# A two-layer hybrid decoder on eight cores: the low parts of the weights made by VectorE alone

### Which function is being tuned?

```python
# D_MODEL 1024, SEQ 512, D_FF 2816, all float32
def reference(x, ...):
    for layer in range(2):
        h = rms_norm(x, norm_g[layer])
        if layer == 0:   # 1024 -> 5632 columns: chunked gating | dilated attention, 3 groups x 8 heads x 64
            x = x + mixer_ab(h, ab_w_in, ..., ab_w_out)
        else:            # 1024 -> 2560 columns: GLU, causal conv w=31, LayerNorm, silu | gated conv w=3
            x = x + mixer_cd(h, cd_w_in, ..., cd_w_out)
        h = rms_norm(x, ffn_norm_g[layer])
        x = x + (silu(h @ w_gate) * (h @ w_up)) @ w_down
    return x
```

### What does the change do?

VectorE writes all columns of w_lo, with one instruction for each chunk of 2048, and for the two chunks by halves with two of 1024: the first half where its quarter was, the second behind the two halves of gained(). In the first eight pieces it writes 512 columns instead of 320. GpSimd keeps the rotations, the gating and the taps. One semaphore, w_lo_ready, stands in the place of lo_dve and lo_pool.

```diff
@@ -470,8 +470,7 @@
             def chunk(c):
                 old = before_in_slot(c)
                 if old is not None and old < SPLIT_CHUNKS:
-                    sp.wait_ge(lo_dve, split_count(old))
-                    sp.wait_ge(lo_pool, split_count(old))
+                    sp.wait_ge(w_lo_ready, split_count(old))
                 elif old is not None:
                     sp.wait_ge(*used(old))
                 elif SPARE.get(c) == 0:
...
@@ -525,11 +523,6 @@
             return z[:, k % 4 * W:(k % 4 + 1) * W]
-        def lo_columns(n, c=None):
-
-
-            return n // 4 if c in BY_HALVES else n * 5 // 8
-
         @block.gpsimd
         def _(pool):
             steps = [0]
...
@@ -539,18 +532,6 @@
                 steps[0] += 1
                 ins.then_inc(pstep, 1)
                 pool.wait_ge(pstep, steps[0])
-
-            def split_lo(c):
-                n = chunk_size(c)
-                at = lo_columns(n, c)
-                if c in BY_HALVES:
-                    z, cut = columns(c, at, n // 2)
-                    pool.wait_ge(half_hi, BY_HALVES.index(c) + 1)
-                    pool.tensor_tensor(cut(w_lo), z, cut(w_hi).bitcast(F32), ALU.subtract)
-                    at = n // 2
-                z, cut = columns(c, at, n)
-                pool.wait_ge(hi_ready, split_count(c))
-                pool.tensor_tensor(cut(w_lo), z, cut(w_hi).bitcast(F32), ALU.subtract).then_inc(lo_pool, 1)
             def rotate(t):
...
@@ -576,18 +557,7 @@
             pool.wait_ge(vecs_loaded, 16)
             pool.tensor_tensor(q_gain[:], vecs[:, V_QG:V_QG + 3], vecs[:, V_KG:V_KG + 3], ALU.mult).then_inc(pads_zero, 1)
-            m = lo_columns(W)
-            for k in range(KD):
-                c = k // 4
-                pool.wait_ge(hi_ready, k + 1)
-                hi, lo = (first_piece(z[:, c % SPLITS, :], k)[:, m:W] for z in (w_hi, w_lo))
-                pool.tensor_tensor(lo, first_piece(raw(c), k)[:, m:W], hi.bitcast(F32), ALU.subtract).then_inc(lo_pool, 1)
             for t in range(len(TILES)):
-                b, kind, g, a = TILES[t]
-                if first_of_block(t):
-                    split_lo(2 * b + 2)
-                if last_of_block(t):
-                    split_lo(2 * b + 3)
                 if t - 1 in KQ_TILES:
                     rotate(t - 1)
                 if t == 3:
...
@@ -601,8 +571,6 @@
                         pool.wait_ge(ln_done, a + 1)
                         step(pool.tensor_tensor(vg[0:Q, a, :], vg[0:Q, a, :], rows[0:Q, 0, :], ALU.mult))
                         pool.tensor_tensor(vg[0:Q, a, :], vg[0:Q, a, :], rows[0:Q, 1, :], ALU.add).then_inc(vln_ready, 1)
-            for c in range(C_OUT + 2, SPLIT_CHUNKS):
-                split_lo(c)
             pool.wait_ge(cT_ready, 1)
             for n, (i, e) in enumerate(POOL_TAPS):
...
@@ -833,8 +801,7 @@
         @block.tensor
         def _(pe):
             def split_ready(c):
-                pe.wait_ge(lo_dve, split_count(c))
-                pe.wait_ge(lo_pool, split_count(c))
+                pe.wait_ge(w_lo_ready, split_count(c))
             def passes(o, x_hi, x_lo, hi, lo, first, last):
...
@@ -1285,12 +1250,15 @@
             def split_lo(c):
                 n = chunk_size(c)
-                z, cut = columns(c, 0, lo_columns(n, c))
-                if c in BY_HALVES:
-                    v.wait_ge(half_hi, BY_HALVES.index(c) + 1)
-                else:
-                    v.wait_ge(hi_ready, split_count(c))
-                v.tensor_tensor(cut(w_lo), z, cut(w_hi).bitcast(F32), ALU.subtract).then_inc(lo_dve, 1)
+                z, cut = columns(c, n // 2 if c in BY_HALVES else 0, n)
+                v.wait_ge(hi_ready, split_count(c))
+                v.tensor_tensor(cut(w_lo), z, cut(w_hi).bitcast(F32), ALU.subtract).then_inc(w_lo_ready, 1)
+
+            def split_lo_first_half(c):
+
+                z, cut = columns(c, 0, chunk_size(c) // 2)
+                v.wait_ge(half_hi, BY_HALVES.index(c) + 1)
+                v.tensor_tensor(cut(w_lo), z, cut(w_hi).bitcast(F32), ALU.subtract)
             def normalise_kq(t):
...
@@ -1324,8 +1291,8 @@
                     .then_inc(xl_ready, 1)
                 c = k // 4
                 v.wait_ge(hi_ready, k + 1)
-                hi, lo = (first_piece(z[:, c % SPLITS, :], k)[:, 0:m] for z in (w_hi, w_lo))
-                v.tensor_tensor(lo, first_piece(raw(c), k)[:, 0:m], hi.bitcast(F32), ALU.subtract).then_inc(lo_dve, 1)
+                hi, lo = (first_piece(z[:, c % SPLITS, :], k) for z in (w_hi, w_lo))
+                v.tensor_tensor(lo, first_piece(raw(c), k), hi.bitcast(F32), ALU.subtract).then_inc(w_lo_ready, 1)
             for k in range(KD):
                 v.wait_ge(sq_ready, k + 1)
                 if k == 0:
...
@@ -1398,7 +1365,6 @@
             v.wait_ge(amask_loaded, 16)
-            v.wait_ge(lo_pool, split_count(C_OUT - 1))
             for hd in range(HEADS):
                 v.wait_ge(scores_done, hd + 1)
                 if hd >= 2:
...
@@ -1437,11 +1403,11 @@
                             .then_inc(xTl, 1)
                 add(0)
-                split_lo(ahead_c)
+                split_lo_first_half(ahead_c)
                 gained(0)
                 add(1)
                 gained(1)
-                for c in range(ahead_c + 1, ahead_c + 3):
+                for c in range(ahead_c, ahead_c + 3):
                     split_lo(c)
                 v.wait_ge(ss_ready, which + 1)
                 link(v.tensor_scalar(st_m[0:Q, 0:1], ssum[0:Q, which:which + 1], 1 / D, EPS, ALU.mult, ALU.add))
```

More of the change, by code:

```diff
@@ L315, in build @@
                                      "gmlp_loaded", "amask_loaded", "xres_loaded", "stored"))
-        hi_ready, lo_dve, lo_pool, chunk_done = sem("hi_ready"), sem("lo_dve"), sem("lo_pool"), sem("chunk_done")
+        hi_ready, w_lo_ready, chunk_done = sem("hi_ready"), sem("w_lo_ready"), sem("chunk_done")
         half_hi, row_used, last_row_loaded = sem("half_hi"), sem("row_used"), sem("last_row_loaded")
@@ L483, in chunk @@
                     sp.wait_ge(*used(C_OUT - 2 + half))
-                    sp.wait_ge(lo_dve, split_count(C_OUT + 1 - half))
-                    sp.wait_ge(lo_pool, split_count(C_OUT + 1 - half))
+                    sp.wait_ge(w_lo_ready, split_count(C_OUT + 1 - half))
                 elif raw_slot(c) in (RING + 4, RING + 5):
@@ L903, in project_first @@
                     pe.matmul(ps[:, bank_of(a), :], of_tokens(xg_lo[:, 0, :], kind, g, a), hi, start=False, stop=False)
-                pe.wait_ge(lo_dve, 1)
-                pe.wait_ge(lo_pool, 1)
+                pe.wait_ge(w_lo_ready, 1)
                 for a in range(tiles):
@@ L909, in project_first @@
                     pe.wait_ge(xl_ready, k + 1)
-                    pe.wait_ge(lo_dve, k + 1)
-                    pe.wait_ge(lo_pool, k + 1)
+                    pe.wait_ge(w_lo_ready, k + 1)
                     for a in range(tiles):
```

### What does the profiler show before the change?

One profiled execution on the slowest core, in us unless ns is written; L12 is line 12 of the kernel. 1 busy time (PEld: TensorE's weight loads), 2 busy tenths in 40 slices (PEclk: granted clock), 3 DMA queues, 4 the chain that ended last, 5 costly groups with the idle time before them and its releaser, 6 DMA issues.

```text
span 449.9 us, 5599 instructions; the slowest of 8 cores (429.0 to 449.9 us)
## 1 busy us (share of the span) xinstructions
PE 423.9 (94%) x2119; PEld 292.4 (65%) x2119; DVE 266.8 (59%) x437; ACT 194.0 (43%) x196; POOL 245.1 (54%) x162
## 2 busy tenths in 40 slices
PE   5999999997998897999999999999889899999997
PEld 4999976995996666667666666766555463333332
DVE  1674224999958999244699888877895822100000
ACT  3673256126117171756686767766661020010100
POOL 2335156848637777452479999999965900000000
PEclk9799999999899896999999999999998868888888
DMA  7999945622223994499999999999999999988910
GB/s 164 297 283 358 331 176 194 217 87 95 93 95 102 328 350 154 164 310 313 307 306 312 318 337 295 315 330 336 342 335 304 334 343 347 347 299 251 331 74 23
DMA packets 21161, 115.87 MB, mean 258 GB/s; under 512 B 2288, under 2 KB 5200, under 8 KB 8976
## 3 DMA queue, kind: packets, MB, share of 16 engines
q1 hardware_dynamic: 20848, 115.13, 78.3%
q10 hardware_dynamic: 288, 0.39, 0.3%
HBM read 115.25 MB, written 0.26 MB: 257 GB/s over the span
## 4 chain that ended last, share of the span: by engine, by line
PE 74%; DVE 18%; POOL 2%; issue 2%; DMA 2%; ACT 1%; SPq 0%; DVEq 0%; ACTq 0%
PE ps L1125 18%; PE ps L841 17%; PE ps L843 15%; PE ps L842 15%; DVE w_lo L1293 6%; PE ps L857 3%; POOL taps_pool L611 2%; DMA ring<-w_all 2%; PE ps L959 1%; PE ps L963 1%; DVE kn L1308 1%; PE ps L972 1%; DVE st_y L1284 1%; ACT w_hi L640 1%; DVE st_m L1301 1%
## 5 line engine op out<-in xcount | busy, mean ns | idle before, releaser
L553 POOL TENSOR_TENSOR w_lo<-ring,w_hi 128x768 fp32r<-128x768 f32 (+1 forms) x43 | 113.6, 2657 | 56.8 <-ACT w_hi L640 56.3
L1293 DVE TENSOR_TENSOR w_lo<-ring,w_hi 128x1280 fp32r<-128x1280 f32 (+1 forms) x43 | 84.9, 1981 | 39.3 <-ACT w_hi L640 39.2
L841 PE MATMUL ps<-w_hi,xg 128*128 128x512 f32 (+1 forms) x204 | 85.9, 421 | 10.2 <-DVE w_lo L1293 6.8
L640 ACT ACTIVATE w_hi<-ring 128x2048 fp32r<-128x2048 f32 (+1 forms) x43 | 80.6, 1875 | 34.1 <-PE ps L843 33.0
L843 PE MATMUL ps<-w_lo,xg 128*128 128x512 f32 (+1 forms) x204 | 82.7, 406 | 0.0
L842 PE MATMUL ps<-w_hi,xg 128*128 128x512 f32 (+1 forms) x204 | 82.6, 405 | 0.0
L841 PEld LDWEIGHTS ps<-w_hi,xg 128*128 128x128 f32 (+1 forms) x204 | 52.9, 259 | 16.9 <-issue 12.4
L843 PEld LDWEIGHTS ps<-w_lo,xg 128*128 128x128 f32 (+1 forms) x204 | 52.8, 259 | 5.4
L842 PEld LDWEIGHTS ps<-w_hi,xg 128*128 128x128 f32 (+1 forms) x204 | 53.1, 260 | 4.8
L841 PE MATMUL ps<-w_hi,xT_hi 128*96 128x512 f32 (+1 forms) x120 | 47.6, 396 | 4.6 <-DVE w_lo L1293 2.1
L553 POOL TENSOR_TENSOR w_lo<-extra,w_hi 128x768 fp32r<-128x768 f32 x16 | 47.7, 3009 | 2.6 <-ACT w_hi L640 2.6
(11 more groups left out here) (205 smaller groups left out, 620.0 us busy)
## 6 DMA issues: line engine op xcount, KB each, us to landing
ring<-w_all SPq DMA_DIRECT2D x56, 1024.0 KB, 8.1
extra<-w_all SPq DMA_DIRECT2D x31, 1024.0 KB, 8.1
w_raw<-w_all SPq DMA_DIRECT2D x6, 1024.0 KB, 16.2
ring<-w_all SPq DMA_DIRECT2D x6, 768.0 KB, 13.0
xT<-xT_d SPq DMA_DIRECT2D x8, 256.0 KB, 8.8
ring<-w_all SPq DMA_DIRECT2D x8, 256.0 KB, 9.8
xg_raw<-w_all SPq DMA_DIRECT2D x2, 1024.0 KB, 9.7
extra<-w_all SPq DMA_DIRECT2D x2, 768.0 KB, 12.3
```

The costliest lines, as they stand in the source:

```text
L553: pool.tensor_tensor(cut(w_lo), z, cut(w_hi).bitcast(F32), ALU.subtract).then_inc(lo_pool, 1)
L640: act.activation(cut(w_hi), z, ACT.Copy).then_inc(hi_ready, 1)
L841: pe.matmul(o, x_hi, hi, start=first, stop=False)
L1293: v.tensor_tensor(cut(w_lo), z, cut(w_hi).bitcast(F32), ALU.subtract).then_inc(lo_dve, 1)
```

### What were the times without the change?

| | |
|---|---|
| time, median of 3 | 437.71 us (436.82 to 437.99) |
| profiled execution, slowest core (7) | span 449.9 us |
| the same execution, core 2 | span 431.5 us, mean granted clock 0.975 |
| busy, slowest core | PE 423.9 us, DVE 266.8, ACT 194.0, POOL 245.1 |
| w_lo of ring chunks, GpSimd | 43 instructions, 113.6 us, mean 2657 ns |
| w_lo of ring chunks, VectorE | 43 instructions, 84.9 us, mean 1981 ns |
| read from HBM by a core | 115.25 MB |

### What was predicted before the run?

The prediction took GpSimd's share to pace the first FFN and the weight stream to limit the end. Gains of 3 to 4 us late and 1 us early, against stalls, were netted to about 4.5 us: 433 us, range 427 to 439 us.

### Faster or slower?

Change in run time: -2.5%.

The changed kernel takes 427.10 us at the median against 437.71 us, a ratio of 0.9752 (95% interval 0.9716 to 0.9789), so it is 10.6 us faster. Run again on another chip it takes 425.83 us against 437.94 us, a ratio of 0.9718 (0.9678 to 0.9758). In some profiled executions, that of before among them, the cores of one die run at a lower granted clock and take longer; stages are then read on the other die, and kernels that show such a die in every execution are compared on cores 0 to 3.

What follows compares the result with a forecast made beforehand.

Steps and rivals of the forecast that it cites:

- the prices of the splits: VectorE alone costs about 1.03 ns per column, so a 2048-column split takes about 2.3 us, 0.8 us sooner than GpSimd.
- the limit late in the kernel: At the end of the kernel the weights set the end: the chain holds 23.7 us of DMA there.
- the gain before the attention: Before 185 us: splits of 2.89 us fall to 2.3, those of 1.49 rise to 2.3, rotations stop queuing; 1 us gained.
- gaps in the weight stream late in the kernel: Late in the kernel, only gaps in the weight stream can be given back, taken as 3 to 4 us.
- The sum itself: Whole kernel: 3 to 4 us late and 1 us early, against stalls at the chunks by halves; net about 4.5 us.
- a stall of about 1.5 us at each of the two chunks split by halves: At both chunks by halves, the second half waits behind VectorE's gains: about 1.5 us each, partly hidden under the stream.
- The first FFN's pace: First FFN: GpSimd paces chunks at about 3.06 us; TensorE needs 2.8 us, so 0.27 us less over some 33 chunks.
- The way to the other side: q/k stage: 0.8 us more per undisturbed split over 7 splits, DMA giving nothing back, near 443 us; chance of slower 0.15.

### Why was the prediction wrong in size?

Forecast was 433 us, 4.7 us faster, with 427 to 439 us as the range; measured were 427.10 us, 10.6 us faster, inside the range at its very edge and more than twice the forecast gain. The direction held, and so did the prices of the splits and the limit late in the kernel; the gain before the attention was mis-sized. The main cause of the gain: GpSimd's subtracts stopped VectorE's operations, short ones above all, and without them the stages up to the attention's last head are about 8 us shorter.

**The term that failed: 1 us of gain before the attention.** Measured were about 8 us: the attention's last head is done at 204.9 us instead of 212.7 (213.6 over all eight cores). With VectorE alone only up to the second chunk of the attention's output projection, and the old shares behind, the kernel took 0.9765 of the time before, nearly the whole 0.9752 of the change. On cores 0 to 3 of one chip that kernel took 423.8 us against 434.6. The forecast added up the splits on the chain (2.89 us falls to 2.3, 1.49 rises to 2.3) and found them nearly to cancel. It had seen that the engines delay each other, but looked for the delay only in the splits. On core 2 the 25 splits up to the attention's end in fact cost VectorE 12.8 us more (44.8 to 57.6), and the 174 short operations beside them, which the sum left out, gave 13.1 back (50.9 to 37.8): the normalisation of q and k is a chain of dependent 8-column VectorE operations of 0.17 us each, and when GpSimd began a 768-column subtract, the next one took 1.71 us. One such chain, from the start of the split to that of kn, took 9.5 us before and 5.7 us after. VectorE is therefore no less busy; what became shorter, on the same core, is the time for which TensorE stands still (11.9 to 6.4 us up to the end of the q/k stage) and TensorE's own work there (147.1 to 141.6 us). How much of this is due to the short operations, and how much to chunks that no longer wait for two engines, no run separates; the full GpSimd queue explains 2.9 us at most.

The forecast also held that only gaps in the weight stream late in the kernel could be given back, 3 to 4 us. There were gaps early as well: from 110 to 160 us the DMA engines are busy for 0.56 of the time, and the 8 us won there move the whole rest of the stream forward (with VectorE alone only up to that point, the store of the output is issued 7.0 us earlier).

**The sum itself.** 3 to 4 us late and 1 us early make 4 to 5 us before any stall is taken off. The forecast named a stall of about 1.5 us at each of the two chunks split by halves and still came to 4.5, so it gave the stalls no weight. That slip was luck: with the stalls taken off, the forecast would have lain still further from the 10.6 us measured.

**The main cause, shown.** GpSimd's reading subtracts and VectorE's two-input operations take turns. With GpSimd doing a subtract of no use beside each split, its result awaited by nobody, the kernel took 465.50 us, 5.6% more than before the change, and a 2.29 us split became 3.55 us. With memsets of about the same length in its place the splits stayed at 2.29 us and cores 0 to 3 took 423.1 us, against 434.6 before the change on the same chip: 11.5 us gained, where the change itself gained these cores 13.5 on another chip. With 256 columns left to GpSimd, they took 2.58 us beside VectorE's 2.03 us, and 0.73 us at best.

The Trainium skill, SBUF — State Buffer, section "Who interferes with whom", states that a VectorE instruction with two SBUF inputs contends with a GpSimd instruction that reads SBUF, "not with one that only writes it". The trace agrees: 3.55 us beside the subtract, 2.29 beside the memset. The same section calls the pair of ports that the two engines share "an exclusive lock" and says that the order of issue decides who blocks. The trace agrees: GpSimd's 256 columns, begun 0.04 us behind VectorE's split of 2.03 us, took 2.58 us.

**Terms that held.** 2048 columns on VectorE alone take 2.29 us (forecast 2.3). The first FFN's pace fell from 3.06 to about 2.8 us per chunk, and the stretch from the attention's end into layer 1's input projection from 125.0 to 120.2 us, where 3 to 4 us of gaps in the weight stream, less some stall, had been forecast. That the stream sets the end fits the runs: the last stretch took 91 to 94 us in every kernel tried, whether its start came at 324 us or at 368, and the chain ends in a load of 24 to 27 us. It is not the only limit: on three cores whose clock was 0.81 there, the same stretch took 108.3 us in the kernel before.

**A term that was sized well and then left out.** The two chunks split by halves were said to stall 1.5 us each, partly hidden. TensorE waits 1.42 us for the second half at each. In a kernel that leaves GpSimd its part of them (and 1/8 of the others) TensorE stands still for 0.8 us in that stretch where the changed kernel has 4.6, so with the small waits around them they cost about 2 us each. That kernel was level with the changed one on the same chip (0.9695 and 0.9718 of before): it loses 2.5 us before the attention ends, and of the 4.3 us that it wins on the changed kernel in that stretch (115.9 us against 120.2) 2 to 3 are given back in the last one. So the stalls are in part hidden under the stream, as forecast.

**The way to the other side** (0.8 us more for each undisturbed split on VectorE, 443 us) did not come: VectorE was busy 44.5 of 50 us in the q/k stage against 42.3 before, but the stage ended sooner, since the short operations were no longer stopped.

Open: what the change is worth in the late part alone. With VectorE alone only behind the second chunk of the attention's output projection, the slowest core took 441.70 us against 440.94 us, but cores 0 to 3 took 430.2 against 434.6, so about 4 us on the cores that kept their clock; why cores 4 to 7 ran at a clock of about 0.94 in every execution of that kernel is not known. Also open is how the 2.9 us at the attention's end, by which the kernel with the memsets trails the changed one, divide between the full GpSimd queue and a load (of xnat, the residual input) that comes later in that kernel.

### What carries over to other kernels?

Before work is shared between VectorE and GpSimd, look in the timeline for short VectorE operations that take ten times as long as their neighbours: they mark where GpSimd's long instruction stops a dependent chain, and that price stands in no row of the shared work itself. Where two engines take turns, sharing a subtract does not make it ready sooner (2.6 us with 1/8 on GpSimd, 2.29 with none); it costs nothing only where the sum of the turns stays under the pace of the engine behind them (2.8 us here), and away from chains of short dependent operations. Where GpSimd's part can run while VectorE is needed for something else, as in the chunks by halves, keep it.

### What did the runs show of the hardware that was not expected?

- A VectorE operation on 8 columns takes 0.17 us, and 1.71 us when a GpSimd subtract of 768 columns (1.81 us undisturbed) has just begun. The wait stands in the row's duration, not in the idle time before it, so VectorE looked busy (266.8 us before, 267.8 after, with the other 3/8 of the columns of w_lo).
- The one that starts second waits, whichever it is: VectorE's 1280 columns took 2.97 us behind a GpSimd subtract that began 0.22 us earlier, and GpSimd's 256 columns took 2.58 us when VectorE had begun 0.04 us earlier.
- GpSimd memsets left the two-input subtracts at 2.29 us, but a tensor_scalar with one input, int32 on 96 x 8, took 0.76 us beside one, where it takes 0.17 elsewhere. One in float32 on 128 x 8 took 1.27 us beside a GpSimd multiply of 1.30 us, in the changed kernel too. So a single input does not always spare a VectorE operation.
